# Reciprocals of the softmax sums moved from VectorE to GpSimd, as a power of -1

### Which function is being tuned?

```
s_w = einsum('bqgrd,bkgd->bqgrk', qc, kw) * scale        # window branch; s_s, selected blocks, alike
p_w = masked_softmax(s_w, m_w)                           # exp(s - max) / sum(exp(s - max))
o_w = einsum('bqgrk,bkgd->bqgrd', p_w, vw)
out = g[..., 0:1] * o_c + g[..., 1:2] * o_s + g[..., 2:3] * o_w
```

### What does the change do?

VectorE no longer makes the reciprocals. GpSimd raises the same sums to the power of -1 in a `tensor_tensor` with a column of -1.0, waits for its own result, and goes on to its scaling. A memset on VectorE, once, fills that column ahead of the attention.

```diff
@@ over_sums_times_gates (GpSimd)
         if it[0] == "su" and it[1:] == (0, 0):
             pool.wait_ge(st.gs_in, 16 * NH)
+        if un == 0:
+            pool.wait_ge(st.prep, 1)
+        pool.tensor_tensor(st.coef[:, un % 4, 0:nh], st.sums[:, un % 4, 0:nh],
+                           st.minus[:, 0:1].to_broadcast([P, nh]), ALU.pow).then_inc(st.coef_step, 1)
         pool.wait_ge(st.coef_step, un + 1)
@@ prep_dve_values (VectorE)
+    chain(dve.memset(st.minus[:, :], -1.0))
     dve.memset(st.nmax[:, :, :], 0.0).then_inc(st.prep, 1)
@@ dve_attention (VectorE)
-    def coefficients(it):
-
-        un, nh = plan.unit[it], plan.n_heads(it)
-        coef = st.coef[:, un % 4, 0:nh]
-        taken(st, dve, plan.index[it])
-        if un >= 4:
-            dve.wait_ge(st.p_ready, un - 3)
-        dve.reciprocal(coef, st.sums[:, un % 4, 0:nh]).then_inc(st.coef_step, 1)
-
@@
-        if plan.unit_at(n - 1):
-            coefficients(plan.unit_at(n - 1))
@@ buffers
+        st.minus = own("minus", [P, 1])
```

### Where does the old version spend its time?

The page is one execution under the profiler, slowest core; times in us unless marked ns, Lnnn a source line. Parts: engine busy times, 40 slices in busy tenths (PEclk is TensorE's granted clock), DMA queues, the critical chain, the costliest instruction groups (busy, mean ns, idle before and its releaser), DMA issues.

```text
span 3052.0 us, 52115 instructions
## 1 busy us (share of the span) xinstructions
PE 2892.2 (95%) x19771; PEld 2756.9 (90%) x19771; DVE 1893.0 (62%) x3302; ACT 1112.9 (36%) x2297; POOL 500.6 (16%) x444
## 2 busy tenths in 40 slices
PE   7999999999999999998889888898899999999999
PEld 6999999999999998998787777775799999999999
DVE  6323347766777754457557777774646777766773
ACT  3000123433333322332356665663613333333331
POOL 4111340000000013000145333332243000000000
PEclk9999999999999999999879999997999999999999
DMA  3111111111111113410100000002030111111112
GB/s 121 48 43 41 43 35 49 42 43 46 48 48 48 41 49 89 139 66 29 44 14 1 1 1 1 1 22 79 28 114 35 49 49 48 41 41 48 48 48 80
DMA packets 52739, 142.26 MB, mean 47 GB/s; under 512 B 8619, under 2 KB 23851, under 8 KB 51243
## 3 DMA queue, kind: packets, MB, share of 16 engines
q1 hardware_dynamic: 52586, 140.22, 13.5%
HBM read 125.53 MB, written 18.73 MB: 47 GB/s over the span
## 4 chain that ended last, share of the span: by engine, by line
PE 73%; DVE 16%; ACT 5%; issue 4%; POOL 1%; DMA 1%; DVEq 0%; SPq 0%; ACTq 0%; POOLq 0%
PE acc L122 41%; PE acc L466 7%; PE acc L908 7%; DVE x L712 3%; PE acc L1532 3%; PE aux L466 3%; PE aux L1591 3%; DVE pt_l L1659 2%; PE acc L485 2%; DVE nmax L1998 2%; ACT p L1717 1%; ACT pt_h L1666 1%; DVE clo L696 1%; PE acc L1497 1%; PE aux L1606 1%
## 5 line engine op out<-in xcount | busy, mean ns | idle before, releaser
L122 PE MATMUL acc<-m,whi 128*128 128x364 f32 x1536 | 298.2, 329 | 0.0
L104 ACT ACTIVATE whi<-raw 128x1024 fp32r<-128x1024 f32 x112 | 117.9, 1053 | 420.2 <-PE acc L122 392.8
L122 PEld LDWEIGHTS acc<-m,whi 128*128 128x128 f32 x1536 | 261.4, 188 | 0.2
L466 PE MATMUL acc<-bh,chi 128*128 128x272 f32 x1176 | 246.7, 291 | 9.4 <-DVE x L712 9.4
L1788 POOL TENSOR_SCALAR p<-p,coef,gates 128x640 f32<-128x640 f32 (+7 forms) x256 | 198.6, 782 | 343.7 <-DVE coef L1954 342.9
L466 PE MATMUL acc<-bl,chi 128*128 128x272 f32 x1176 | 242.8, 288 | 0.0
L466 PE MATMUL acc<-bh,clo 128*128 128x272 f32 x1176 | 242.8, 288 | 0.0
L122 PE MATMUL acc<-hhi,whi 128*128 128x364 f32 x960 | 215.0, 333 | 28.7 <-DVE wlo L110 11.0
L908 PE MATMUL acc<-rhi,hhi 128*128 128x256 f32 x720 | 211.2, 293 | 19.4 <-DVE rlo L981 19.4
L1717 ACT ACTIVATE p<-acc,nmax 128x640 f32<-128x640 f32 (+8 forms) x272 | 185.8, 689 | 97.5 <-DVE nmax L1998 71.4
L1666 ACT ACTIVATE pt_h<-acc 128x512 fp32r<-128x512 f32 x344 | 153.2, 496 | 175.3 <-PE acc L1532 173.9
(11 more groups left out here) (267 smaller groups left out, 7138.5 us busy)
## 6 DMA issues: line engine op xcount, KB each, us to landing
raw<-in_w_units_dram SPq DMA_DIRECT2D x168, 512.0 KB, 3.2
rraw<-in_w_rows_dram SPq DMA_DIRECT2D x9, 1024.0 KB, 5.0
x<-in_xT_dram SPq DMA_DIRECT2D x8, 546.0 KB, 8.3
x_spill<-x SPq DMA_DIRECT2D x1, 4368.0 KB, 16.5
x<-x_spill SPq DMA_DIRECT2D x8, 546.0 KB, 4.3
out_yT_dram<-x SPq DMA_DIRECT2D x8, 546.0 KB
cc<-in_cmp_pool_dram SPq DMA_DIRECT2D x16, 256.0 KB, 3.0
out_s_win_dram<-in_cache_win_dram SPq DMA_DIRECT2D x1, 3968.0 KB
```

The source lines that it names most:

```text
L104: act.activation(st.whi[:, slot, :], st.raw[:, slot, :], ACT.Copy).then_inc(st.w_hi, 1)
L122: ins = pe.matmul(st.acc[:, 3 * m_set + n, 0:PIECE], w[:, slot, c:c + P], h[k][:, n * PIECE:(n + 1) * PIECE], start=(k == 0 and n_pass == ...
L466: ins = pe.matmul(st.terms[term % 4][:, c, :], w[:, i, k * P:(k + 1) * P], h[:, k, c * QT:(c + 1) * QT], start=(k == 0 and n_pass == 0), s ...
```

### How fast was the old version?

| | before |
|---|---|
| median of 3 runs | 3057.78 us (3057.0 to 3058.62) |
| profiled execution | 3053.84 us, span 3052.0 us |
| TensorE busy | 2892.2 us, 95% |
| VectorE busy | 1893.0 us, 62% |
| ScalarE busy | 1112.9 us, 36% |
| GpSimd busy | 500.6 us, 16% |
| reciprocals of the sums, VectorE | 192, of one, two or four columns for the prompt and the sequences, 1515.8 to 2194.4 us |

### What did the forecast say?

The attention's ring of short steps holds up TensorE; 20 us gained from VectorE's freed queue less 12 to 16 us for the longer way gives 4 to 8 us gain: likeliest 3051 us, 8 in 10 between 3032 and 3095.

### What happened to the run time?

The edit hardly moved the run time (+0.5%).

| | before | after |
|---|---|---|
| median | 3055.91 us (6 runs, 3045.7 to 3058.62) | 3072.34 us (6 runs, 3067.48 to 3081.71) |
| ratio to before | | 1.005, 95% interval 1.0036 to 1.0064 |
| span of the profiled execution | 3052.0 us | 3068.0 us |
| TensorE busy | 2892.2 us | 2892.8 us |
| VectorE busy | 1893.0 us | 1874.7 us |

TensorE does the same work in the same busy time; its idle time is what grew, from 159.8 us (3052.0 - 2892.2) to 175.2 us (3068.0 - 2892.8). VectorE was relieved of 18 us and GpSimd got 120 us more. The attention, from its first maximum of compressed scores to the end of its units, took 691.1 us before (1511.9 to 2203) and 703.0 us after (1514 to 2217): 11.9 of the 16 us lie there. The stretches ahead of it and behind it are longer by about 2 us each, which no run here explains.

The account below looks back on a forecast made before the run.

Parts of the forecast that it names:

- a ring of short steps through four engines: Attention, about 1515 to 2200 us: scores, maximum, exponential, reciprocal, GpSimd scaling, transposes, split copies; said to hold up TensorE.
- 60 to 80 units: Attention units, of 192 reciprocals, where the scaling ends TensorE's wait; some 0.2 us more each.
- The price of the power: GpSimd in the attention: power estimated at 0.3 us for one to four columns, from tensor copies of 184 ns.
- the way from the sums to the scaling: Attention, end of sums' read to GpSimd scaling: 0.6 us with two semaphore steps, in place of 0.37.
- 12 to 16 us: Attention: predicted cost of the longer way to the scaled exponentials, some 0.2 us over 60 to 80 units.
- The gain of the freed queue: VectorE's queue in the attention: maxima no longer behind reciprocals; a third of 62.2 us idle, 20 us, counted as gain.
- 4 to 8 us of gain: Whole kernel: sum of the freed queue's 20 us gain and the longer way's 12 to 16 us cost.
- ScalarE's waits for the maxima: Attention: ScalarE idle 61.3 us for maxima that VectorE's queue held behind the reciprocal of the unit before.
- The forecast's way to a slower kernel: GpSimd power of about 1 us: 60 to 80 waits grow some 0.9 us, about 3100 us; slower by over 0.2%: 0.38.

### Why was the prediction wrong?

**The main cause.** The change made the kernel 16 us slower (3055.91 to 3072.34 us) because GpSimd's power of -1 is slow and stands between the exponentials and their scaling. It takes 0.56 us for one column, 0.71 for two, 1.02 for four, where VectorE's reciprocal took 0.15 to 0.18. With a multiplication of the same shape in its place (0.2 us), which leaves out the division by the sums, and all else unchanged, the kernel took 3057.5 us, a ratio of 0.9994 to the kernel before (0.9981 to 1.0008), against 1.005 with the power. With VectorE's reciprocals put back beside either, unused, the same exchange is worth more: 1.0011 with the multiplication, 1.008 with the power. With every power made twice the kernel took 3122.96 us.

**Where it acts.** The forecast said that the change acts only in the attention, on a ring of short steps through four engines. That held in the main: the span grew by 16.0 us, 11.9 of them in the attention, and TensorE's busy time by 0.6, and TensorE's matmuls stood idle for the scaled exponentials for 31.6 us in 37 waits, against 13.1 us in 17 before. The weight loads, on whose 57 waits the forecast built its 60 to 80 units, waited as often as before (56) and a little longer (52.2 us against 44.3); it was the matmuls behind them that came to wait more often.

**The price of the power was set too low.** The prediction took 0.3 us for one to four columns, reasoning from a copy of 0.18 us, and 0.6 us for the way from the sums to the scaling. Measured were 0.74 us for one head and 1.20 us for four, against 0.37 and 0.39 before. So the extra in a unit without other delays was 0.37 to 0.8 us and not 0.2. Over all 192 units it would be about 83 us (an estimate: 144 x 0.37, 32 x 0.52 and 16 x 0.81, the middle one from the power's 0.71 us). Read unit by unit from the traces it was 66 us (114.5 to 180.3), because in a quarter of the units before the way had been longer than 0.5 us, mostly as VectorE came late to the reciprocal; the forecast took 0.37 us for all of them. What this way costs by itself is shown by the kernel with the power and with VectorE's old queue: 1.008 of the kernel before, 24 us (18 to 31), where the forecast had 12 to 16 us. The idea that only part of the delay would reach the end was right: it is 24 of the 59 us by which the ways of that kernel exceed those before (173.3 against 114.5 us).

By the Trainium skill, page "GPSIMD Engine Reference", section "Performance versus the Vector engine", an elementwise `tensor_tensor` on GpSimd, measured there with an addition, takes about 2.6 cycles for each element of a partition. The multiplication does not contradict it, and is too small to confirm it: 198, 195 and 200 ns at one, two and four columns. The power does not agree: each further column took 151 to 157 ns, and the measurement decides.

**The gain of the freed queue was set too high.** The prediction saw VectorE idle for 62.2 us ahead of the reciprocals and counted a third, 20 us, as gain. Measured by putting the reciprocals back without using them, the queue is worth 5 us (ratio 1.0011 against 0.9994, with the multiplication) to 9 us (1.008 against 1.005, with the power), at the edge of what the runs can tell; in the profiled executions of both pairs TensorE's idle time was the same within 2 us, so the gain may be nothing. Even with no reciprocals anywhere the kernel took 3046.47 us, 13 us (8 to 18) under the one before as it ran beside it (3059.24 us), so no arrangement of them had 20 us to give. In the forecast's sum, a cost of 24 us in place of 12 to 16 and a gain of at most 9 us in place of 20 turn its 4 to 8 us of gain into the loss. The 62.2 us of waiting did vanish, but VectorE's waits for scores went from 44.6 to 80.4 us and those for the high copies from 48.8 to 76.6 us in the kernel with the multiplication: 155.6 us of waiting before, 157.0 after. And ScalarE's waits for the maxima, which were to come earlier, stayed at 59.6 us, against 61.3 before. The idle time was hardly on the path: it was spent ahead of the reciprocal before, and ahead of the next steps once the reciprocal was gone. Which other step of the ring holds the pace was not tested.

**The other side.** The forecast's way to a slower kernel was a power of about 1 us, with 3100 us. The mechanism was the one that acted, at a little over half that length for most units, with a smaller part of it reaching the end: it had each of 60 to 80 waits grow by the full delay. The time lay inside the range (3032 to 3095 us), which was wide enough for both signs; the direction, a gain, was wrong.

**Was it the clock?** Hardly, for the change itself. Between the maxima of the compressed scores of the second and third query tile the changed kernel took 53.7 us, against 45.5 before, at a mean granted clock of 0.72 of the full 2.4 GHz against 0.83, with TensorE busy for 45.5 us against 39.0. In the stage of the sequences it was the other way round (0.80 against 0.71). Over the whole execution the clock is 0.974 against 0.975 and the busy time is the same to 0.6 us, so it explains the shape of the difference and not its size. With every power made twice it is otherwise: of the 54.7 us by which the attention then grew over the changed kernel, 24.7 were busy time of the same matmuls, at 0.90 in place of 0.93.

### What carries over to other kernels?

Before an operation is moved to another engine, ask for the duration of that very operation there: a copy of the same size told 0.18 us, the power took 0.56 to 1.02. An instruction between a producer and its consumer in a ring can cost time even if both engines have idle time: here some 60 us of longer way, summed over all units, cost about 24 us. So the engine with the shortest instruction is the first candidate, even if its queue is the fuller one. Idle time ahead of an instruction is a gain only if what stands behind it in the queue is ready by then: look at what those instructions waited for, and expect the idle time to move there.

### What was not expected of the hardware?

- A power on GpSimd grows steeply with its width: 0.56, 0.71 and 1.02 us at one, two and four columns, while a multiplication stays at 0.20 us.
- A semaphore between two instructions of GpSimd itself costs about as much as one from another engine: 0.10 us from the end of the power to the scaling that waits for it (1865.31 to 1865.41), 0.09 us from ScalarE's read to the power (1864.67 to 1864.76). From VectorE's reciprocal to GpSimd it was 0.18 us (1853.34 to 1853.52).
- The cost grew faster than the delay. The power in place of a multiplication made the way of a unit with one head 0.36 us longer (0.38 to 0.74) and cost 15 to 17 us (3057.5 us with the multiplication; ratios 1.005 and 0.9994). The second power made it another 0.63 us longer, 1.75 times as much, and cost 47 to 51 us (3122.96 us against 3076.11 and 3072.34), three times as much. About half of this second cost was not waiting but TensorE's busy time at a lower granted clock.
